# Scan stage: rotated state left as four products, skip term as diagonal matmuls, two scratch tiles in PSUM

## What was changed

The scratch tiles `tA` and `w_` move from SBUF into the PSUM banks of `pT`. GpSimd writes the four products of `g_` with cosine and sine as bf16 into a wider `hb` and no longer adds them up; ScalarE negates one of the four, and TensorE sums them in PSUM (eight matmuls of 256 columns instead of four). The skip coefficients are split into a bf16 value and its remainder, ScalarE builds 32 diagonal matrices from them ahead of the turns, and two matmuls of 512 columns per turn put the skip term into `py`. GELU reads `py` itself. The part of `py` that needs no `hb` is issued before the wait for it. The code of the other stages is as it was.

```diff
-        tA, tB, w_ = (at(n_, [128, 2, 256], F32, sc_at + 2048 * k) for k, n_ in enumerate(("tA", "tB", "w_")))
-        yf = [at("yf%d" % j, [128, 512], F32, sc_at + 8192 + 2048 * j) for j in range(2)]
-        uA, uB = (at(n_, [128, 2, 256], F32, sc_at + 12288 + 2048 * k) for k, n_ in enumerate(("uA", "uB")))
-        et2 = at("et2", [128, 4, 256], F32, sc_at + 4096)
+        hb1 = at("hb1", [128, 4, 258], BF16, sc_at)
+        tB = at("tB", [128, 2, 256], F32, sc_at + 2080)
+        et2 = at("et2", [128, 4, 256], F32, sc_at + 4128)
+        dg = [at("dg%d" % k, [128, 16, 128], BF16, sc_at + 8224 + 4096 * k) for k in range(2)]
+        yf = [at("yf%d" % j, [128, 512], F32, sc_at + 8224 + 2048 * j) for j in range(2)]
...
-        hb = [F("hb%d" % j, [128, 2, 258], BF16) for j in range(2)]
+        hb = [F("hb0", [128, 4, 258], BF16), hb1]
+        dhl = F("dhl", [128, 2, 16], F32)
+        dhb = F("dhb", [128, 16], BF16)
...
+        pTf = [g.ps("pT%d" % j, [128, 512], F32, st) for j in range(2)]
+        pT = [t_.bitcast(BF16)[:, :].rearrange("p (a b) -> p a b", b=128) for t_ in pTf]
+        tA, w_ = (t_[:, :].rearrange("p (a b) -> p a b", b=256) for t_ in pTf)
...
-            pool.memset(hb[0][:], 0.0)
-            pool.memset(hb[1][:], 0.0)
+            pool.memset(hb[0][:], 0.0).then_inc(s_hz, 1)
+            pool.wait_ge(s_cin, 64)
+            pool.tensor_copy(out=dhb[:], in_=dco[:]).then_inc(s_dg, 1)
+            pool.tensor_copy(out=dhl[:, 0], in_=dhb[:])._wait_ge(s_dg, 1).then_inc(s_dg, 1)
+            pool.tensor_tensor(out=dhl[:, 1], in0=dco[:], in1=dhl[:, 0], op=ALU.subtract)._wait_ge(s_dg, 2).then_inc(s_dg, 1)
+            pool.wait_ge(s_wC, 16)
+            pool.memset(hb[1][:], 0.0).then_inc(s_hz, 1)
...
+            act.wait_ge(s_dg, 3)
+            for n in range(16):
+                for k in range(2):
+                    act.activation(out=dg[k][:, n, :], in_=g.idb[:, :], func=AF.Identity, scale=dhl[:, k, n:n + 1]).then_inc(s_dg, 1)
...
+            if n == 0:
+                dve.wait_ge(s_wB, 8)
             if n in (2, 6):
                 dve.wait_ge(s_fr, 2 + n // 4 + 1)
-            od.up(dve.tensor_tensor(out=tA[:], in0=pb[j][:], in1=bc(etc), op=ALU.mult)._wait_ge(s_pb, n + 1))
+            od.up(dve.tensor_tensor(out=tA, in0=pb[j][:], in1=bc(etc), op=ALU.mult)._wait_ge(s_pb, n + 1))
...
-            bc = lambda t_: t_[:, n % 8, :].unsqueeze(1).to_broadcast([128, 2, 256])
             pool.wait_ge(s_g, n + 1)
-            if n:
-                pool.wait_ge(s_h, n)
-            op.up(pool.tensor_tensor(out=uA[:], in0=g_[j][:], in1=bc(etc), op=ALU.mult))
-            op.up(pool.tensor_tensor(out=uB[:], in0=g_[j][:], in1=bc(ets), op=ALU.mult))
-            if n >= 2:
+            if n < 2:
+                pool.wait_ge(s_hz, n + 1)
+            else:
                 pool.wait_ge(s_py, n - 1)
-            op.up(pool.tensor_tensor(out=hb[j][:, 0, 2:258], in0=uA[:, 0, :], in1=uB[:, 1, :], op=ALU.subtract)._wait_ge(op.h, op.n))
-            pool.tensor_tensor(out=hb[j][:, 1, 2:258], in0=uA[:, 1, :], in1=uB[:, 0, :], op=ALU.add).then_inc(s_h, 1)
+            bc = etc[:, n % 8, :].unsqueeze(1).to_broadcast([128, 2, 256])
+            op.up(pool.tensor_tensor(out=hb[j][:, 0:2, 2:258], in0=g_[j][:], in1=bc, op=ALU.mult))
+            bs_ = ets[:, n % 8, :].unsqueeze(1).to_broadcast([128, 2, 256])
+            pool.tensor_tensor(out=hb[j][:, 2:4, 2:258], in0=g_[j][:], in1=bs_, op=ALU.mult).then_inc(s_h, 1)
 
         def act_last(n):
             j = n % 2
             act.activation(out=gl[:, 0, :, n], in_=g_[j][:, :, 255], func=AF.Copy)._wait_ge(s_g, n + 1).then_inc(s_gl, 1)
 
+        def act_negate(n):
+
+            act.activation(out=hb[n % 2][:, 3, 2:258], in_=hb[n % 2][:, 3, 2:258], func=AF.Copy, scale=-1.0)._wait_ge(s_h, n + 1).then_inc(s_hn, 1)
+
         def pe_out(n):
             j = n % 2
+            if n == 0:
+                pe.wait_ge(s_dg, 35)
             if n >= 2:
-                pe.wait_ge(s_yf, n - 1)
-            pe.wait_ge(s_h, n + 1)
+                pe.wait_ge(s_y8, n - 1)
             o0, o1 = py[j][:, 0:256], py[j][:, 256:512]
             y_ = lambda a, c: wC[:, n, c, 4 + 4 * a:8 + 4 * a, :].rearrange("p a b -> p (a b)")
-            pe.matmul(o0, lhsT=y_(0, 0), rhs=hb[j][:, 0, 1:257], start=True, stop=False)
-            pe.matmul(o0, lhsT=y_(0, 1), rhs=hb[j][:, 1, 1:257], start=False, stop=False)
-            pe.matmul(o0, lhsT=KK[:, n, 0:128], rhs=u8[:, n, 0, :], start=False, stop=True)
-            pe.matmul(o1, lhsT=y_(1, 0), rhs=hb[j][:, 0, 1:257], start=True, stop=False)
-            pe.matmul(o1, lhsT=y_(1, 1), rhs=hb[j][:, 1, 1:257], start=False, stop=False)
+            both = u8[:, n].rearrange("p a b -> p (a b)")
+            pe.matmul(py[j][:, :], lhsT=dg[0][:, n, :], rhs=both, start=True, stop=False)
+            pe.matmul(py[j][:, :], lhsT=dg[1][:, n, :], rhs=both, start=False, stop=False)
+            pe.matmul(py[j][:, :], lhsT=KK[:, n, 0:128], rhs=both, start=False, stop=False)
             pe.matmul(o1, lhsT=KK[:, n, 128:256], rhs=u8[:, n, 0, :], start=False, stop=False)
-            pe.matmul(o1, lhsT=KK[:, n, 0:128], rhs=u8[:, n, 1, :], start=False, stop=True).then_inc(s_py, 1)
-
-        def dve_skip(n):
-            j = n % 2
-            if n >= 2:
-                dve.wait_ge(s_y8, n - 1)
-            dve.scalar_tensor_tensor(out=yf[j][:], in0=u8[:, n].rearrange("p a b -> p (a b)"), scalar=dco[:, n:n + 1], in1=py[j][:], op0=ALU.mult, op1=ALU.add)._wait_ge(s_py, n + 1).then_inc(s_yf, 1)
+            pe.wait_ge(s_h, n + 1)
+            for c, k in ((0, 0), (1, 1), (1, 2)):
+                for a, o_ in ((0, o0), (1, o1)):
+                    pe.matmul(o_, lhsT=y_(a, c), rhs=hb[j][:, k, 1:257], start=False, stop=False)
+            pe.wait_ge(s_hn, n + 1)
+            pe.matmul(o0, lhsT=y_(0, 0), rhs=hb[j][:, 3, 1:257], start=False, stop=False)
+            pe.matmul(o1, lhsT=y_(1, 0), rhs=hb[j][:, 3, 1:257], start=False, stop=True).then_inc(s_py, 1)
 
         def act_gelu(n):
-            act.activation(out=u8[:, n].rearrange("p a b -> p (a b)"), in_=yf[n % 2][:], func=AF.Gelu_apprx_tanh)._wait_ge(s_yf, n + 1).then_inc(s_y8, 1)
+            act.activation(out=u8[:, n].rearrange("p a b -> p (a b)"), in_=py[n % 2][:], func=AF.Gelu_apprx_tanh)._wait_ge(s_py, n + 1).then_inc(s_y8, 1)
...
-                if n >= 1:
-                    dve_skip(n - 1)
...
+                if n < 16:
+                    act_negate(n)
```

More of the change, by code:

```diff
@@ L552, in ssm_stage @@
         sc_at = up32(g.nc.sbuf_base)
-        g.sb("z_scratch", [128, 4096], F32, st)
+        g.sb("z_scratch", [128, 4104], F32, st)
         tm = [at("tm%d" % (2 + c), [128, 2, 16, 16], F32, sc_at + 2048 * c) for c in range(2)]
-        tA, tB, w_ = (at(n_, [128, 2, 256], F32, sc_at + 2048 * k) for k, n_ in enumerate(("tA", "tB", "w_")))
-        yf = [at("yf%d" % j, [128, 512], F32, sc_at + 8192 + 2048 * j) for j in range(2)]
-        uA, uB = (at(n_, [128, 2, 256], F32, sc_at + 12288 + 2048 * k) for k, n_ in enumerate(("uA", "uB")))
-        et2 = at("et2", [128, 4, 256], F32, sc_at + 4096)
+        hb1 = at("hb1", [128, 4, 258], BF16, sc_at)
[3 more added lines that the diff above has]
+        yf = [at("yf%d" % j, [128, 512], F32, sc_at + 8224 + 2048 * j) for j in range(2)]
         bT, s_raw, s_bT = g.bT, g.s_raw, g.s_bT
@@ L586, in ssm_stage @@
         py = [g.ps("py%d" % j, [128, 512], F32, st) for j in range(2)]
-        pT = [g.ps("pT%d" % j, [128, 8, 128], BF16, st) for j in range(2)]
+        pTf = [g.ps("pT%d" % j, [128, 512], F32, st) for j in range(2)]
+        pT = [t_.bitcast(BF16)[:, :].rearrange("p (a b) -> p a b", b=128) for t_ in pTf]
+        tA, w_ = (t_[:, :].rearrange("p (a b) -> p a b", b=256) for t_ in pTf)
         pkk = g.ps("pkk", [128, 2, 256], F32, st)
@@ L595, in ssm_stage @@
         s_us, s_u8, s_usm = g.sem("z_us"), g.sem("z_u8"), g.sem("z_usm")
-        s_pb, s_tt, s_g, s_h, s_gl, s_py, s_yf, s_y8 = (g.sem("z_" + k) for k in ("pb", "tt", "g", "h", "gl", "py", "yf", "y8"))
+        s_pb, s_tt, s_g, s_h, s_gl, s_py, s_y8 = (g.sem("z_" + k) for k in ("pb", "tt", "g", "h", "gl", "py", "y8"))
+        s_dg, s_hz, s_hn = (g.sem("z_" + k) for k in ("dg", "hz", "hn"))
         s_sp, s_sv, s_sa = (g.sem("z_samples_" + k) for k in ("pe", "dve", "act"))
@@ L846, in pe_gate @@
             pe.wait_ge(s_yT, 36 * 16)
-            pe.wait_ge(s_yf, 16)
+            pe.wait_ge(s_y8, 16)
             for k, (co, b) in enumerate(GLU):
@@ L858, in act_gate @@
         def act_gate():
-            act.wait_ge(s_yf, 16)
             act.wait_ge(s_y8, 16)
```

## The computation

```python
def ssm_mixer(u, h0_re, h0_im, a_re, a_im, log_dt, b_re, b_im, c_re, c_im, d_skip, w_glu):
...
    bu_re = jnp.einsum('bsgc,gnc->bsgn', ug, bb_re)
    bu_im = jnp.einsum('bsgc,gnc->bsgn', ug, bb_im)
...
    acr, aci, bcr, bci = lax.associative_scan(_complex_scan_combine, (a_full_re, a_full_im, bu_re, bu_im), axis=1)
    h_re = acr * h0_re[:, None] - aci * h0_im[:, None] + bcr
    h_im = acr * h0_im[:, None] + aci * h0_re[:, None] + bci
    y = (jnp.einsum('bsgn,gcn->bsgc', h_re, c_re.astype(f32))
         - jnp.einsum('bsgn,gcn->bsgc', h_im, c_im.astype(f32))
         + d_skip.astype(f32).reshape(N_SSM_GROUPS, SSM_GROUP) * ug)
    y = jax.nn.gelu(y.reshape(B, S, D_SSM))
    z = y * jax.nn.sigmoid(y @ w_glu.astype(f32))
    return z.astype(u.dtype), h_re[:, -1], h_im[:, -1]
```

## Baseline

| what | value |
|---|---|
| median of 3 runs | 1347.75 us (1344.96 to 1348.61) |
| the profiled execution's own time | 1350.53 us, its slowest core's span 1348.6 us |
| engines over the span | PE 76%, DVE 66%, ACT 41%, POOL 26% |
| stretch 268 to 365 us (the turns), busy | PE 39.69 us, DVE 79.62 us, ACT 30.37 us, POOL 61.57 us |
| granted TensorE clock in that stretch | 0.52 |
| DMA engines in that stretch | 0.16 busy |
| skip term on DVE (L779) | 16 operations, median 748 ns |
| share of the chain that ended last | PE 42%, DVE 21%, DMA 12%, issue 10%, POOL 6% |

### Profiler output for the unedited kernel

The page is one execution under the profiler, slowest core; times in us unless marked ns, Lnnn a source line. Parts: engine busy times, 40 slices in busy tenths (PEclk is TensorE's granted clock), DMA queues, the critical chain, the costliest instruction groups (busy, mean ns, idle before and its releaser), DMA issues.

```text
span 1348.6 us, 18315 instructions; the slowest of 8 cores (1331.1 to 1348.6 us)
## 1 busy us (share of the span) xinstructions
PE 1019.5 (76%) x6114; PEld 518.8 (38%) x6152; DVE 885.3 (66%) x1258; ACT 546.9 (41%) x1115; POOL 352.6 (26%) x344
## 2 busy tenths in 40 slices
PE   2558886334354776765776688899999999999998
PEld 0224443222122333433433234455555555444443
DVE  2796778688645899887997056666666666622322
ACT  1335655243133665654765133344444444311111
POOL 4123334256633464543653210000011000000000
PEclk9679998555586887986987789899999999999999
DMA  8645765201288999999999949323334421023231
GB/s 158 188 163 158 219 203 182 51 27 37 67 179 150 232 246 244 250 248 256 212 257 222 185 104 273 149 51 59 56 55 80 86 39 33 17 95 125 98 122 48
DMA packets 61394, 189.59 MB, mean 141 GB/s; under 512 B 10436, under 2 KB 21444, under 8 KB 52600
## 3 DMA queue, kind: packets, MB, share of 16 engines
q0 software_dynamic: 27072, 124.79, 41.8%
q1 hardware_dynamic: 34232, 63.63, 14.9%
HBM read 216.49 MB, written 29.62 MB: 182 GB/s over the span
## 4 chain that ended last, share of the span: by engine, by line
PE 42%; DVE 21%; DMA 12%; issue 10%; POOL 6%; SPq 4%; POOLq 2%; ACT 2%; DVEq 0%; ACTq 0%
PE opx L1587 12%; PE fpa L1509 6%; PE opx L1514 6%; PE opx L1509 6%; PE optr L1514 6%; DVE s_kt L129 5%; DVE s_sc L130 4%; DMA s_kt<-cache_k,s_idx 3%; DMA s_vb<-cache_v,s_idx 3%; PE opx L1434 3%; DMA kt_early<-cache_k,s_idx 2%; POOLq L73 2%; DMA raw_cs<-c_re 2%; DMA oxt<-xp 2%; POOL s_kt L113 1%
## 5 line engine op out<-in xcount | busy, mean ns | idle before, releaser
L1215 ACT ACTIVATE eE<-psS 128x512 bf16<-128x512 f32 (+3 forms) x320 | 153.2, 533 | 100.1 <-PE psS L1154 66.2
L1587 PE MATMUL opx<-wdb,mT 128*128 128x512 bf16 (+1 forms) x733 | 162.0, 381 | 3.9 <-DVE mT L1554 3.1
L1148 PE MATMUL psS<-qkT 64*128 64x512 bf16 (+3 forms) x320 | 64.0, 391 | 73.7 <-ACT eE L1215 50.3
L129 DVE TENSOR_TENSOR s_kt<-s_kt,s_qbc 128x2048 f32<-128x2048 f32 x48 | 109.6, 2284 | 4.2 <-DMA s_kt<-cache_k,s_idx 3.8
L120 POOL DMA_INDIRECT s_vb<-cache_v,s_idx x64 | 84.5, 1320 | 102.2 <-PE s_pso L1126 75.1
L130 DVE TENSOR_REDUCE s_sc<-s_kt 128x32 f32<-128x2048 f32 x48 | 109.7, 2286 | 1.7
L1126 PE MATMUL s_pso<-s_vb,s_pdz 128*16 128x512 bf16 x256 | 86.0, 472 | 31.7 <-DMA s_vb<-cache_v,s_idx 20.5
L1587 PEld LDWEIGHTS opx<-wdb,mT 128*128 128x128 bf16 (+1 forms) x748 | 72.8, 98 | 93.0 <-issue 5.5
L1166 PE MATMUL psO<-vA,eE 128*128 128x129 bf16 x1088 | 103.7, 241 | 0.5
L113 POOL DMA_INDIRECT s_kt<-cache_k,s_idx x48 | 71.4, 1488 | 110.0 <-DVE s_sc L130 85.4
L1166 PEld LDWEIGHTS psO<-vA,eE 128*128 128x128 bf16 x1088 | 73.8, 107 | 51.1 <-issue 50.7
(11 more groups left out here) (281 smaller groups left out, 1824.6 us busy)
## 6 DMA issues: line engine op xcount, KB each, us to landing
wup<-w_up POOLq DMA_DIRECT2D x22, 512.0 KB, 7.8
xt<-xp SPq DMA_DIRECT2D x16, 512.0 KB, 5.5
oxt<-xp SPq DMA_DIRECT2D x16, 512.0 KB, 8.4
xscr<-oxt SPq DMA_DIRECT2D x16, 512.0 KB, 7.5
dxt<-xscr SPq DMA_DIRECT2D x16, 512.0 KB, 3.3
o_yp<-dxt SPq DMA_DIRECT2D x16, 512.0 KB, 2.6
wdb<-w_down POOLq DMA_DIRECT2D x22, 256.0 KB, 10.8
winb<-w_in POOLq DMA_DIRECT2D x4, 1024.0 KB, 14.5
```

The lines of the kernel that those rows point to most:

```text
L129: g.dve.tensor_tensor(out=kt[:], in0=kt[:], in1=qb[:].unsqueeze(1).to_broadcast([128, 4, 512]), op=ALU.mult)._wait_ge(g.k_kt[T % 4], 16 * ...
L1215: act.activation(out=eE[i % 4][:, qlo:512], in_=psS[i % 3][:, qlo:512], func=AF.Exp, scale=0.125)._wait_ge(s_qk, i + 1).then_inc(s_ex, 1)
L1587: m = pe.matmul(px[i % 2][:n, hf, :], lhsT=mT[:, fc, c0:c0 + n], rhs=wdb[:, fc, hf * 512:(hf + 1) * 512], start=(fc == 0), stop=(fc == NFC ...
```

## A guess before measuring

A two-turn loop through VectorE, GpSimd and TensorE was taken as the bound, its round falling from 11.5 to about 9.2 us: 13 x 1.15 = 15 us, plus 1, less 1 to 2 twice; 1347.75 - 14 = about 1334 us, range 1326 to 1343.

## Measured

New time over old: 0.9855, so faster.

The changed kernel takes 1328.18 us (median of 4 runs), the kernel before 1348.18 us in the same comparison: ratio 0.9855, with a 95% interval of 0.9834 to 0.9876. Every ratio here leaves out the runs, one of these four among them, in which the cores of one die showed a lower clock and a clearly longer time. The forecast was 1334 us with a range of 1326 to 1343 us.

What follows compares the result with a forecast made beforehand.

Steps and rivals of the forecast that it cites:

- The loop bounds the turns: Turns: a two-turn loop of 11.5 us bounds them; losing GpSimd's two combining operations saves 1.7 us per round.
- Operands in PSUM save VectorE about 0.8 us a round: VectorE: with one operand in PSUM, two or three operations take 0.3 us less each, 0.8 us per round.
- The skip operation leaves VectorE, but mostly sat beside the loop: VectorE in the turns: the skip operation goes, but mostly sat beside the loop; no saving per round given.
- TensorE's part of the loop grows by 0.2 us: TensorE behind `hb`: eight instead of seven matmuls of 0.21 us, so +0.2 us.
- a higher clock might add: TensorE in the turns: busier, it may be granted more than 0.52 of its clock, adding a few us.
- ScalarE's sine tables cost 1 to 2 us at each of turns 4 and 8: ScalarE around turns 4 and 8: sine tables make the negation late, costing 1 to 2 us each.
- The last turn saves 1 us: Last turn: GELU follows the matmuls directly, saving some 1 us more.
- The diagonal matrices fit ScalarE's idle time: ScalarE: the 32 diagonal matrices fall into its idle 15.9 us and should cost nothing.
- the gain reaches the end: Stages behind the turns: they hang on the last turn and move forward, so 1347.75 - 14 = about 1334 us.
- The slower outcome that was feared: VectorE's PSUM operations cost 0.3 us more each, 32 activations overrun ScalarE's idle time by 4 us: about 1354 us.
- 15 and 1 us less twice 1 to 2 us: Turns: 13 x 1.15 = 15 us from turn 2 to 15, last turn 1 us, less turns 4 and 8.

## Review

### Why the prediction held, and the steps in it that were wrong

The main cause of the gain is that a loop of two turns in the scan stage (VectorE's rotation and scans, GpSimd's back rotation, the output matmuls, the input matmuls queued behind them) went from 11.5 us to about 7.9 us, and the 16 turns from 92.7 us to 70.8 us, while the rest of the kernel kept its length (983 and 984 us on the slowest core). No single part did it. Added one after another the parts give: GpSimd's products and the reordered matmuls 92.7 - 81.6 = 11.1 us; with the skip term on TensorE as well, 81.6 - 76.5 = 5.1 us; with the scratch tiles in PSUM too, 76.5 - 70.8 = 5.7 us. The order matters: taken out of the finished kernel alone, the skip's move is worth 8.2 us, GpSimd's part 7.9 us and PSUM 5.7 us. The parts also touch each other: while the skip term is still on VectorE, GpSimd's part costs 2.1 us ahead of turn 2, and the skip's move gives them back.

- *The loop bounds the turns, and GpSimd's two combining operations are worth 1.7 us a round, 11 us over 13 turns.* The direction is right, and that 11.1 us came is partly luck. GpSimd's part alone took 11.1 us off the turns, and the ratio to the kernel before was 0.993. But in the five undisturbed turns from 10 to 15 it took off 28.5 - 22.7 = 5.8 us, so 1.16 us a turn where 0.85 us had been forecast, and it lost 2.1 us ahead of turn 2. Two things were in it that the forecast did not have: VectorE's work in these turns fell from 25.5 to 22.2 us, as it no longer met GpSimd's combining operations, and the clock rose from 0.50 to 0.73. VectorE was then busy for 22.2 of 22.7 us, so the loop was no longer the bound. No run shortened the loop without changing the clock or VectorE's work, so the loop's own share stays open.
- *Operands in PSUM save VectorE about 0.8 us a round, 5 us over 13 turns.* Right in size, with a cause that the forecast did not name: an operation with two SBUF inputs took 1.11 us when it began inside a GpSimd operation and ended 0.28 us after it, and 0.42 us alone; with an input in PSUM it took 0.43 us inside one. The kernel before had it already: the combining operation of 1.10 us at 308.01 us began inside this GpSimd operation and ended 0.29 us after it.

```profile
307.56 1.26 POOL L750 TENSOR_TENSOR uB<-g,ets 128x512 f32<-128x512 f32 x1
```

Putting the tiles of the changed kernel back in SBUF cost 5.7 us. With the skip term still on VectorE the same move gave less: 81.6 - 79.0 = 2.6 us of turns, and ratios that do not differ (0.9930 and 0.9926). The Trainium skill, page "SBUF — State Buffer", section "SBUF: two separate sides", says that VectorE and GpSimd share a pair of SBUF ports which one of them holds for a whole instruction while the other is blocked, and that a VectorE operation with two SBUF inputs comes under this against a GpSimd operation that reads SBUF. By that rule the combining operation that took 1.11 us waits for GpSimd's end, and the trace agrees: it ended at 323.80 us, GpSimd's operation at 323.52 us.
- *"The skip operation leaves VectorE, but mostly sat beside the loop"*, with no term in the sum but the last turn's. For undisturbed turns this holds: at a clock of 0.74, turns 10 to 15 took 20.9 us with the skip put back on VectorE and 21.5 us in a kernel without a skip term. As a reading of the stage it failed: over all turns the first of these kernels was 7.0 us longer (79.0 against 72.0 us). Most of it, 2.2 us ahead of turn 2 and 2.3 us in turns 5 to 7, lies where ScalarE's sines make the negation late: the skip waits there for the output matmuls (3.26 us ahead of turn 6), and VectorE's tables for the next turns stand behind it. The sum did not suffer, since it described a loop without the operation; a change without this part would have been forecast some 7 us too fast.
- *TensorE's part of the loop grows by 0.2 us, and a higher clock might add "a few us" of gain.* This is the term whose size failed: the sum priced every matmul at 0.21 us, as at 1.2 GHz, and left the clock out. In the round measured TensorE's part fell from 2.67 to 1.66 us, 1.2 us less than forecast, while VectorE's part fell by 1.0 us (forecast 0.8) and GpSimd's by 1.45 us (forecast 1.7). The clock granted there was 1.00, and 0.84 over the turns. At 1.2 GHz TensorE's own work, put at 4.1 us a turn, would already be longer than the 3.9 us that a turn took. Two rounds of one kernel with nearly the same work took 8.9 us at a clock of 0.69 and 7.8 us at 0.94; as an estimate from this, some 1.1 us a round, the clock is worth about 7 us over 13 turns. It was worth next to nothing in the kernel before: idle matmuls raised it from 0.50 to 0.70 and gave 1.4 us of turns, none of it in turns 10 to 15, and a ratio of 0.9992. VectorE was busy there for 26.3 of 28.6 us. The Trainium skill, page "TensorE: Matmul & The Clock Gate", Part 1, says that the lower clock is the default state and that activity releases the throttle; both the idle matmuls and the shorter turns agree with it (0.50 to 0.70 and to 0.69). The two diagonal matmuls take part in it but do not hold the clock alone: without them it was 0.65 to 0.74, and the turns were 1.2 us longer.
- *ScalarE's sine tables cost 1 to 2 us at each of turns 4 and 8.* In sum about right, in place wrong. At turn 8 the negation came late, and turns 7 to 10 gained 18.1 - 15.4 = 2.7 us, some 2.6 us less than three undisturbed turns. At turn 4 the late negation stayed hidden, as VectorE then prepares its next tables for 5 us ahead of turn 6; that fixed work is why turns 2 to 7 gained 6.9 us and not the 8.8 us of five undisturbed turns.
- *The last turn saves 1 us.* It saved 3.7 us on the slowest core: from the last turn's first VectorE operation to the start of the last GELU it was 353.24 to 365.4 us before, 333.76 to 342.2 us after. All of the turn's links count there and not the skip alone.
- *The diagonal matrices fit ScalarE's idle time, and the gain reaches the end.* Right: 9.43 us for 32 of them, 6.71 us left idle, and equal length behind the last GELU. The slower outcome that was feared, dearer VectorE operations on PSUM and an overrun of the idle time, did not come: 0.43 and 0.42 us for the combining operations. The 1354 us put on it need about five dearer operations a turn; with the two or three that the sum counts they are about 1348 us.

The account by stretches: five turns of 1.15 us each were forecast to bring 5.75 us, and turns 10 to 15 brought 28.5 - 19.7 = 8.8 us, 1.76 us a turn. Turns 2 to 7 brought 6.9 us, turns 7 to 10 2.7 us, and what follows turn 15 brought 3.9 us (medians of the eight cores). That is the 22 us within half a microsecond. The forecast's own terms, 15 and 1 us less twice 1 to 2 us, make 12 to 14 us, and it took the upper end. So the measured 20 us exceed the 14 us by the undisturbed turns, whose 0.6 us a turn more is TensorE's 1.2 us a round at the higher clock, and by the last turn.

### What to carry to other kernels

When a loop of waits and one engine's own work lie close together (here 5.75 us a turn against just over 5 us), price every term against both bounds, and against the second one after the change. Ask how much of an engine's busy time is waiting for the engine that you are about to relieve: of VectorE's 5.1 us a turn more than 1 us was that, for with two GpSimd operations a turn instead of four and two tiles in PSUM the same list of operations took 3.94 us.

An operation beside the chain can be free in the undisturbed turns and still cost several microseconds where it has to wait, since all that follows it in its engine's order waits too. Look at the first turn, the last one, and those with extra work. Where TensorE sits at half clock for a whole stage, compute the forecast at both clocks, for a shorter stage may raise it by itself.

### What the runs showed of the hardware

- A VectorE operation with two SBUF inputs of 256 columns took 0.42 us alone and 1.11 us when it began inside a GpSimd operation, and ended 0.28 us after it. With its output and one input in PSUM it took 0.43 us inside one.
- Writing to PSUM instead of SBUF changed little for 512 columns: 0.70 against 0.69 us, one input being in PSUM in both.
- The clock rose with added matmuls and with shorter turns: four idle matmuls a turn in turns of 5.7 us brought it from 0.50 to 0.70, and GpSimd's part alone, with turns of 4.5 us, to 0.69.
- More clock did not make the kernel before faster beyond the measurement: 0.9992, with an interval of 0.9977 to 1.0007.
